# Two tables and two rings of buffers for the rows of the gathered experts

## The edit

The concatenated table becomes two tables, and the ring of 8 KB buffers two rings of nine 4 KB buffers. Pool issues two indirect transfers for each slot: the u rows, once the dot product nine slots earlier is done, and then the v rows, once TensorE has finished the slot nine earlier. VectorE waits for u rows alone, and TensorE waits for v rows.

```diff
-        rows = sb("ex_rows", [P, NB, 2 * D_MODEL])
+        u_rows, v_rows = sb("ex_u_rows", [P, NB, D_MODEL]), sb("ex_v_rows", [P, NB, D_MODEL])
...
+                who = bass.IndirectOffsetOnAxis(ap=expert[:, n // K, n % K:n % K + 1], axis=0)
                 if n >= NB:
-
+                    pool.wait_ge(s["dots_done"], n - NB + 1)
+                pool.indirect_dma_start(u_rows[:, n % NB, :], None, a["u_emb"], who).then_inc(s[f"u_gathered{n % NB}"], 16)
+                if n >= NB:
                     pool.wait_ge(s["y_mm"], n - NB + 1)
-                pool.indirect_dma_start(rows[:, n % NB, :], None, a["uv_emb"], bass.IndirectOffsetOnAxis(ap=expert[:, n // K, n % K:n % K + 1], axis=0)).then_inc(s[f"gathered{n % NB}"], 16)
+                pool.indirect_dma_start(v_rows[:, n % NB, :], None, a["v_emb"], who).then_inc(s[f"v_gathered{n % NB}"], 16)
...
                 pe.wait_ge(s["diag_ready"], n + 1)
+                pe.wait_ge(s[f"v_gathered{n % NB}"], 16 * (n // NB + 1))
                 for half in range(2):
-                    last = pe.matmul(psY[:, half, :], lhsT=diag[:, n % 2, :], rhs=half_of(rows[:, n % NB, D_MODEL:], half), start=(n == 0), stop=(n == SLOTS - 1))
+                    last = pe.matmul(psY[:, half, :], lhsT=diag[:, n % 2, :], rhs=half_of(v_rows[:, n % NB, :], half), start=(n == 0), stop=(n == SLOTS - 1))
...
-                dve.wait_ge(s[f"gathered{n % NB}"], 16 * (n // NB + 1))
+                dve.wait_ge(s[f"u_gathered{n % NB}"], 16 * (n // NB + 1))
...
-                dve.scalar_tensor_tensor(junk[:, n % 2, :], rows[:, n % NB, 0:D_MODEL], 1.0, hrow[:, :], ALU.mult, ALU.mult, accum_out=dot[:, n:n + 1]).then_inc(s["dots_done"], 1)
+                dve.scalar_tensor_tensor(junk[:, n % 2, :], u_rows[:, n % NB, :], 1.0, hrow[:, :], ALU.mult, ALU.mult, accum_out=dot[:, n:n + 1]).then_inc(s["dots_done"], 1)
...
-        "uv_emb": np.concatenate([g["u_emb"][0], g["v_emb"][0]], axis=1),
+        "u_emb": g["u_emb"][0], "v_emb": g["v_emb"][0],
```

More of the change, by code:

```diff
@@ L1617, in experts @@
         pss = ctx.enter_context(nc.psum_tensor("ex_s", [P, 2, 512], F32))
-        s = ctx.enter_context(phase(nc, "experts", "q_mm q_ready s_mm s_ready vorder picked exp_done gate_ready expert_ready dots_done gelu_done weighed diag_ready y_mm y_half norm_step y_added squared gained scaled y_ready " + " ".join(f"gathered{i}" for i in range(NB))))
+        s = ctx.enter_context(phase(nc, "experts", "q_mm q_ready s_mm s_ready vorder picked exp_done gate_ready expert_ready dots_done gelu_done weighed diag_ready y_mm y_half norm_step y_added squared gained scaled y_ready " + " ".join(f"u_gathered{i} v_gathered{i}" for i in range(NB))))
         block = ctx.enter_context(nc.Block())
```

## What the kernel has to compute

```python
eidx = jnp.take_along_axis(cidx, pos, axis=-1)
gate = jax.nn.softmax(best, axis=-1).astype(xb.dtype)
act = jax.nn.gelu(jnp.einsum('nhkd,nd->nhk', u_emb[eidx], xb), approximate=False)
return jnp.einsum('nhk,nhkd->nd', gate * act, v_emb[eidx])
```

## Where the time went without the edit

| what | value |
|---|---|
| median of 3 runs | 925.51 us (923.43 to 929.99) |
| the profiled execution | 919.35 us, span of its slowest core 917.6 us |
| busy, TensorE / VectorE / ScalarE / Pool | 78% / 55% / 36% / 26% |
| software DMA queue | 20368 packets, 141.89 MB, 45.7% of 16 engines' span |
| chain that ended last | DMA of the gathered rows 17%, its largest single line |

### One profiled run, no edit

One profiled execution on the slowest core, in us unless ns is written; L12 is line 12 of the kernel. 1 busy time (PEld: TensorE's weight loads), 2 busy tenths in 40 slices (PEclk: granted clock), 3 DMA queues, 4 the chain that ended last, 5 costly groups with the idle time before them and its releaser, 6 DMA issues. The chain is left out here.

```text
span 917.6 us, 11024 instructions; the slowest of 8 cores (911.0 to 917.6 us)
## 1 busy us (share of the span) xinstructions
PE 718.9 (78%) x3908; PEld 461.7 (50%) x3908; DVE 507.1 (55%) x1257; ACT 327.6 (36%) x839; POOL 242.7 (26%) x262
## 2 busy tenths in 40 slices
PE   4999898999988778996877565877758776858764
PEld 3899636888866356774465223333323333333221
DVE  1453386968759555564023763828384655547434
ACT  3465563334334212443111332424243342424322
POOL 1100001334117443420000532333324241513420
PEclk9999887888888879998699689898989897988999
DMA  8841502120001211112591999999999999999994
GB/s 260 261 134 47 173 0 76 41 70 23 24 1 50 47 47 48 48 48 92 165 349 39 290 337 344 344 325 340 341 341 332 339 342 339 332 339 342 342 331 182
DMA packets 47368, 181.76 MB, mean 198 GB/s; under 512 B 4888, under 2 KB 21952, under 8 KB 29776
## 3 DMA queue, kind: packets, MB, share of 16 engines
q0 software_dynamic: 20368, 141.89, 45.7%
q1 hardware_dynamic: 26800, 38.89, 13.8%
q10 hardware_dynamic: 144, 0.26, 0.1%
HBM read 179.43 MB, written 0.54 MB: 196 GB/s over the span
## 5 line engine op out<-in xcount | busy, mean ns | idle before, releaser
L1672 PE MATMUL ex_ps<-ex_rows,ex_diag 128*128 128x512 f32 x512 | 261.1, 659 | 109.1 <-ACT ex_diag L1708 109.0
L1672 PEld LDWEIGHTS ex_ps<-ex_rows,ex_diag 128*128 128x128 f32 x512 | 102.2, 210 | 263.7 <-ACT ex_diag L1708 156.3
L1789 DVE SCALAR_TENSOR_TENSOR ex_junk<-ex_rows,ex_hrow 128x1024 f32<-128x1024 f32 x128 | 153.0, 1222 | 115.7 <-DMA ex_rows<-in_uv_emb,ex_expert 115.3
L1646 POOL DMA_INDIRECT ex_rows<-in_uv_emb,ex_expert x128 | 135.8, 1061 | 254.4 <-PE ex_ps L1672 237.2
L1699 ACT ACTIVATE ex_act<-ex_dot 128x1 f32<-128x1 f32 x128 | 25.6, 200 | 142.6 <-DVE ex_junk L1789 141.6
L1708 ACT ACTIVATE ex_diag<-c_ident,ex_weight 128x128 f32<-128x128 f32 x128 | 51.4, 402 | 58.1 <-PE ex_ps L1672 55.4
L108 PE MATMUL pj_psn<-mixT,pj_wch 128*128 128x512 f32 (+1 forms) x160 | 67.3, 420 | 4.9 <-DVE pj_wcl L444 3.9
L109 PE MATMUL pj_psn<-mixL,pj_wch 128*128 128x512 f32 (+1 forms) x160 | 66.2, 414 | 0.0
L110 PE MATMUL pj_psn<-mixT,pj_wcl 128*128 128x512 f32 (+1 forms) x160 | 66.2, 413 | 0.0
L596 DVE SCALAR_TENSOR_TENSOR pj_conv<-pj_psn,pj_cw,pj_conv 128x512 f32<-128x512 f32 (+4 forms) x60 | 40.2, 670 | 21.6 <-ACT pj_conv L513 19.8
L108 PEld LDWEIGHTS pj_psn<-mixT,pj_wch 128*128 128x128 f32 x160 | 36.1, 226 | 11.5 <-DVE pj_wcl L444 5.0
(11 more groups left out here) (299 smaller groups left out, 1161.0 us busy)
## 6 DMA issues: line engine op xcount, KB each, us to landing
w_pq<-in_w_pq SPq DMA_DIRECT2D x8, 1024.0 KB, 26.8
wc<-in_w_in SPq DMA_DIRECT2D x12, 512.0 KB, 4.0
in_rows<-in_x SPq DMA_DIRECT2D x8, 512.0 KB, 8.9
nat<-in_w_out SPq DMA_DIRECT2D x8, 512.0 KB, 3.5
in_wt<-in_w_in POOLq DMA_DIRECT2D x3, 1024.0 KB, 12.1
in_wkv<-in_wv_x POOLq DMA_DIRECT2D x2, 1024.0 KB, 9.8
keysT<-in_wq_x SPq DMA_DIRECT2D x1, 2048.0 KB, 8.1
v<-in_wo_x SPq DMA_DIRECT2D x1, 2048.0 KB, 10.6
```

The costliest lines, as they stand in the source:

```text
L1646: pool.indirect_dma_start(rows[:, n % NB, :], None, a["uv_emb"], bass.IndirectOffsetOnAxis(ap=expert[:, n // K, n % K:n % K + 1], axis=0)) ...
L1672: last = pe.matmul(psY[:, half, :], lhsT=diag[:, n % 2, :], rhs=half_of(rows[:, n % NB, D_MODEL:], half), start=(n == 0), stop=(n == SLOTS ...
L1789: dve.scalar_tensor_tensor(junk[:, n % 2, :], rows[:, n % NB, 0:D_MODEL], 1.0, hrow[:, :], ALU.mult, ALU.mult, accum_out=dot[:, n:n + 1]). ...
```

## A guess before measuring

The prediction took the sixteen DMA engines to bound the kernel from about 510 to 904 us. It summed 925.5 + 6 (packets) + 2 (small packets) - 2 (end) = 931.5 us, range 921 to 950.

## On the chip

Run time went up by 8.1%.

The changed kernel takes 1005.29 us (996.12 to 1005.92, 4 runs) beside 926.32 us for the kernel before: a ratio of 1.0815, 95% interval 1.0685 to 1.0944. In all four runs of the changed kernel the slowest core was one of cores 0 to 3, one die of the chip; that lag is part of the change's effect.

What follows compares the result with a forecast made beforehand.

Steps and rivals of the forecast that it cites:

- the DMA engines set the stage: Gather stage, about 510 to 904 us: sixteen DMA engines, 99.2% busy at 338 GB/s, set its length through 128 gathers.
- twice as many packets of half the size cost 6 us: Gather stage: each 8 KB packet becomes two of 4 KB, 1024 more per engine at about 6 ns, 6 us.
- the small ones of the completions 2 us: Gather stage: about 16 small packets per gather double, 128 more per engine, put at 2 us without a pricing row.
- Pool's issue work doubles to 2.4 us a slot: Pool, each slot: two issues of 0.94 us plus 0.27 us ahead of each, under the transfer's 3.1 us, off the path.
- early release of the u buffers brings nothing: Gather stage: engines already full, v buffers still wait for TensorE, the next u issue stands behind them; no gain.
- The 2 us that were to come back at the end: Kernel's end: the last dot product (1.22 us) and its gate run while the last v rows land, about 2 us back.
- the upper end of the range (950 us): Pool's issues stretch past the transfer, towards their 1.98 us maximum, and the stage follows Pool: 950 us.

## Afterwards

### Why the prediction was wrong

The main cause: with two issues a slot, Pool issues indirect transfers in runs, one behind the other (0.94 us each, 0.27 to 0.30 us apart), and during such a run and up to some 5 us after it signals and instructions of the other engines come late on the four cores of one die. There the semaphore update that tells of TensorE's query product is recorded 1.3 to 12.7 us after the matmul's end, in place of 0.01 us, once per head from the third head on; ScalarE takes the product up 0.02 us after the update. VectorE, which needs the scores of the next head that follow from it, waited 133.8 us for them in place of 49.7 on core 0. Nine buffers hold 9 x 3.1 = 28 us of rows (3.1 us is the time of one slot's 1.05 MB at 338 GB/s); with pauses of 21 to 29 us at a head's boundary most of that stock or all of it runs out, and the DMA engines of the slowest core were busy 79.0% of the stage in place of 99.2%. The kernel went from 926.32 to 1005.29 us.

That the time goes with the late handover shows best within one execution. With a second gather of only 16 rows of 64 bytes behind each 8 KB gather, the cores of one die handed over up to 13.0 us late and took 968.3 to 990.6 us; those of the other die, with the same 256 issues and handovers of 0.0 us, took 901.7 to 911.9 us, no longer than the kernel before on that chip (895.1 to 925.9 us).

- **That the DMA engines set the stage, and no wait of Pool or VectorE does.** True of the kernel before, not of the changed one. VectorE's longest pauses at a head's boundary, 11 to 13 us before and covered by outstanding rows, became 21 to 29 us on cores 0 to 3.
- **That twice as many packets of half the size cost 6 us, and the small ones of the completions 2 us.** About the right size. On cores 4 to 7, whose engines stayed full, two packets of 4 KB took 4 to 15 ns more than one of 8 KB before (195 to 200 ns each against 383 to 386 ns), so 4 to 15 us over the 1024 pairs of an engine; 128 more completion writes of 9 ns are about 1 us. On core 7, where nothing came late, the engines stayed 99.4% busy, and from the first dot product to the last it took 399.9 us in place of 392.8, 7 us more, near the forecast 6. The Trainium skill, "DMA: Bandwidth & Descriptors", section "Specifications", gives 512 B as the least transfer for full rate, which agrees with 333 GB/s for rows of 4 KB there.
- **That Pool's issue work doubles to 2.4 us a slot, under the 3.1 us of the bytes, and so stays off the path.** This is the step that failed, and not for the reason that the prediction feared: the second issue was counted as time on Pool alone. As mere time it is off the path: with two one-column power operations behind each single issue Pool took 2.58 us a slot, and the kernel 923.39 us beside 920.33. What counts is that the issues follow one another. With the second gather of 16 rows, which adds almost no data, the kernel took 995.27 us beside 921.65, the whole loss. With 128 added transfers of 128 rows of 64 bytes issued by SyncE it took 947.36 beside 920.33, with no late handover; with the same small rows gathered by Pool, but a power operation between any two of its 256 issues, no late handover either.
- **That early release of the u buffers brings nothing.** Nothing was to be seen of it. With the old waits put back on the two tables the kernel took 994.99 us beside 921.73, much the same loss. The 2 us that were to come back at the end could not be seen beside 79 us.
- **That the upper end of the range (950 us) comes if Pool's issues stretch towards 1.98 us.** They did not: their median stayed at 937 ns. The range had no place for a cost of issues on other engines.

What stays open is what the four cores of a die share that a run of issues holds up. Runs alone do not do it: cores 4 to 7 issued up to 48 in a row with every handover on time from the third head on. The held-up cores also lose records of semaphore updates (5,268 to 6,236 left where the other die has 7,907 or more), so the path that carries updates and their records is a candidate that no run here has tested by itself. Lost records alone are no sign of late signals: with a power between any two issues the four cores that the second gather of 16 rows had held up lacked some 700 of 8,100 records, and even the kernel before lacked 20 to 68 of 5,852 on cores 0 to 3, with every such handover on time. The Trainium skill, "NOTIFIC — the notification-queue block", section 7.1 on overflow, says that backpressure on that path can stall an engine; no run here shows that it did. Every run was recorded, so a share of the recording in the loss is not ruled out. The powers and the transfers by SyncE ran on a chip on which two Pool issues a slot were not tried; only the run with a power between any two issues has its counterpart with late signals on the same chip. Nor did any run with two Pool issues a slot win the time back on such a die. Cores 4 to 7 also lost some 14 to 61 us of span in the profiled execution, 4 to 36 us of it before their first gather, at a granted clock of 0.79 to 0.82 in place of 0.84 to 0.90; that part was not taken apart.

### What to carry to other kernels

Count the issues of a software queue by themselves, not only their bytes and their time on Pool: here one indirect transfer for two rows that stand side by side was worth 79 us more than a buffer released earlier. When two dies or cores with equal work drift apart, compare the same handover between two engines on a fast and a slow core: a consumer that starts 10 us after its producer ended, with nothing else to wait for, points away from bandwidth, and the record of the signal between them tells which of the two is late. And test a suspected feeder with work that costs the same time and nothing else; additions on Pool raised VectorE's dot product from 1222 to 1440 ns, took 966.59 us beside 921.73, and would have given a false yes.

### What the runs showed that was not expected

- The held-up die was cores 0 to 3 of the changed kernel and of the kernel with a tiny second gather of 128 rows, but cores 4 to 7 on the chip that ran the second gather of 16 rows.
- An indirect issue costs Pool nearly the same for 16 to 128 rows: 0.95 us for 128, about 0.89 us for 64, 0.85 us for 16.
- Cutting a gather into two of 64 rows of 8 KB dropped the rate from 338 to 223 GB/s with all engines busy, and cost 200 us (both halves read the same experts' rows).
- Gathers of 4 KB rows ran at 333 GB/s while the queue was kept filled, beside 338 GB/s for rows of 8 KB.
